# Block-diagonal start of the triangular inverses on VectorE, and the last expert block's rows added by a one-hot product

## What was changed

The 32x32 diagonal blocks of all 128 matrices (4 chunks, 8 heads, 4 blocks) are now inverted together ahead of the loop. For that TensorE makes the decays and the score products of each chunk once more in the setup (early_decays, early_products), VectorE masks the blocks, they go through DRAM so that each partition holds one 32x32 block, VectorE inverts them in 31 steps of two operations, and they go back through DRAM to their places. In the loop a chunk's inverse starts from these blocks, and LEVELS is 2. The order of the projections, the layer norm and the fetches around them is changed. At the end, the last expert block's rows aren't scattered: they stay in y_out and are added to each 128 rows of h by a one-hot matmul; h_rows is read after the scatter of the block before. The last block's activations are turned one part earlier and go to x_hi and x_lo.

```diff
+B0 = 32
+NB0 = C // B0
+LEVELS = 2
...
+        blocks = [t.rearrange("(i j h) (s t) -> i j s h t", i=NB0, j=NT, s=B0) for t in block_dram]
+        for j in range(NT):
+            sp.wait_ge(sem("early_blocks"), j + 1)
+            for i in range(NB0):
+                sp.dma_start(blocks[0][i, j], block_in[B0 * i:B0 * i + B0, j]).then_inc(sem("blocks_out"), 16)
+        sp.wait_ge(sem("blocks_out"), 16 * NT * NB0)
+        sp.dma_start(block_A.rearrange("p s t -> p (s t)"), block_dram[0]).then_inc(sem("blocks_in"), 16)
+        sp.wait_ge(sem("filled"), 10 + 3 * NF)
...
         sp.wait_ge(sem("sgu_out"), NF)
         sp.dma_start(w_out, w_out_d).then_inc(sem("w_out_in"), 16)
+        sp.wait_ge(sem("inverted"), B0 - 1)
+        sp.dma_start(block_dram[1], block_T.rearrange("p t c -> p (t c)")).then_inc(sem("blocks_out"), 16)
+        sp.wait_ge(sem("blocks_out"), 16 * (NT * NB0 + 1))
+        for i in range(NB0):
+            src = block_dram[1][i * NT * H:(i + 1) * NT * H, :].rearrange("m (t c) -> t m c", t=B0)
+            sp.dma_start(t_blocks[B0 * i:B0 * i + B0].rearrange("p j h c -> p (j h) c"), src).then_inc(sem("blocks_in"), 16)
...
+        def early_decays(j):
+
+            if j:
+                pe.wait_ge(sem("early_blocks"), j)
+            else:
+                pe.wait_ge(sem("kk_scaled"), NF)
+                pe.wait_ge(sem("emptied"), 10)
+            decays(sgN[:, j, :], 6).then_inc(sem("early_cw"), 1)
+
+        def early_products(j):
+
+            pe.wait_ge(sem("early_prep"), j + 1)
+            for h in range(H):
+                p0, n = HD * (h % 2), h // 2
+                m = pe.matmul(PS[:, 6 + h % 2, n * C:(n + 1) * C], f(early_b)[p0:p0 + HD, n, :], f(early_a)[p0:p0 + HD, n, :],
+                              start=True, stop=True, skip_group_check=True)
+            m.then_inc(sem("early_ab"), 1)
...
+        project_rows(0)
+        early_decays(0)
+        for j in range(NT - 1):
+            project_rows(j + 1)
+            early_products(j)
+            early_decays(j + 1)
+        pe.wait_ge(sem("w_rv_in"), 2 * 16 * KD)
+        project(w_r, 0)
+        early_products(NT - 1)
+        project(w_r, 1)
+        mix_positions(0)
+        project(w_r, 2)
+        mix_positions(1)
+        project(w_r, 3)
+        project(w_v, 0)
+        project(w_v, 1)
+        mix_positions(2)
+        project(w_v, 2)
+        mix_positions(3)
+        project(w_v, 3)
+        log_decays()
...
+        def early_exps(j):
+            act.wait_ge(sem("early_cw"), j + 1)
+            if j:
+                act.wait_ge(sem("early_prep"), j)
+            cw = PS[:, 6:8, :].rearrange("p a b -> p (a b)").rearrange("p (f c) -> p f c", f=NF)
+            nc.scalar.activation(f(early_ex), cw[:, :, C:2 * C], ACT.Exp)
+            nc.scalar.activation(f(early_inv), cw[:, :, 0:C], ACT.Exp, scale=-1.0).then_inc(sem("early_exps"), 1)
...
+        def early_blocks(j):
+
+            tokens = slice(j * C, (j + 1) * C)
+            dve.wait_ge(sem("early_exps"), j + 1)
+            nc.vector.scalar_tensor_tensor(f(early_a), kkT[:, :, tokens], -1.0, f(early_ex), ALU.mult, ALU.mult)
+            step(nc.vector.tensor_tensor(f(early_b), kkT[:, :, tokens], icT[:, :, tokens], ALU.mult))
+            nc.vector.tensor_tensor(early_b, early_b, early_inv, ALU.mult).then_inc(sem("early_prep"), 1)
+            dve.wait_ge(sem("early_ab"), j + 1)
+            for i in range(NB0):
+                rows_ = slice(B0 * i, B0 * i + B0)
+                got = PS[rows_, 6:8, :].rearrange("p q (n t) -> p n q t", n=NF)[:, :, :, B0 * i:B0 * i + B0]
+                below = cst[rows_, CST["below_block"]].rearrange("p (n q t) -> p n q t", n=1, q=1).broadcast_to([B0, NF, 2, B0])
+                m = nc.vector.tensor_tensor(block_in[rows_, j].rearrange("p (n q) t -> p n q t", q=2), got, below, ALU.mult)
+            m.then_inc(sem("early_blocks"), 1)
+
+        for j in range(NT):
+            early_blocks(j)
+
+        def invert():
+
+            dve.wait_ge(sem("blocks_in"), 16)
+            step(nc.vector.memset(block_T, 0.0))
+            step(nc.vector.memset(block_T.rearrange("p t c -> p (t c)")[:, 0:B0 * B0:B0 + 1], 1.0))
+            for k in range(B0 - 1):
+                n, m = B0 - 1 - k, k + 1
+                tmp = block_tmp[:, 0:n * m].rearrange("p (t c) -> p t c", t=n)
+                step(nc.vector.tensor_tensor(tmp, block_A[:, k, k + 1:B0].rearrange("p (t o) -> p t o", o=1).broadcast_to([P, n, m]),
+                                              block_T[:, k:k + 1, 0:m].broadcast_to([P, n, m]), ALU.mult))
+                nc.vector.tensor_tensor(block_T[:, k + 1:B0, 0:m], block_T[:, k + 1:B0, 0:m], tmp, ALU.add).then_inc(sem("inverted"), 1)
+                dve.wait_ge(sem("inverted"), k + 1)
+
+        dve.wait_ge(sem("sgu_in"), 96)
+        for j in range(NT):
+            dve.wait_ge(sem("emptied"), 10 + 2 * NF + j + 1)
+            step(nc.vector.bn_stats(bnst, vN[:, j, :]))
+            step(nc.vector.bn_aggr(bnag[:, 2 * j:2 * j + 2], bnst))
+        nc.vector.tensor_scalar(vr, bnag.rearrange("p (j t) -> p j t", t=2)[:, :, 1], LN_EPS, None, ALU.add).then_inc(sem("ln_var"), 1)
+        dve.wait_ge(sem("ln_rs"), 1)
+        for j in range(NT):
+            step(nc.vector.tensor_scalar(vN[:, j, :], vN[:, j, :], bnag[:, 2 * j:2 * j + 1], vr[:, j:j + 1], ALU.subtract, ALU.mult))
+            step(nc.vector.tensor_tensor(vN[:, j, :], vN[:, j, :], ln_rows[:, 0, :], ALU.mult))
+            nc.vector.tensor_tensor(vN[:, j, :], vN[:, j, :], ln_rows[:, 1, :], ALU.add).then_inc(sem("ln_done"), 1)
+
+        def position_gate(n):
+
+            dve.wait_ge(sem("sgu_mixed"), n + 1)
+            b4 = f(bs)[:, n:n + 1, :].broadcast_to([P, NT, C])
+            nc.vector.tensor_tensor(dT[:, 0, :].rearrange("p (j i) -> p j i", j=NT),
+                                    PS[:, 7, :].rearrange("p (j i) -> p j i", j=NT), b4, ALU.add).then_inc(sem("mix_read"), 1)
+            dve.wait_ge(sem("mix_read"), n + 1)
+            nc.vector.tensor_tensor(uT[:, n, :], dT[:, 0, :], uT[:, n, :], ALU.mult).then_inc(sem("sgu_out"), 1)
+            dve.wait_ge(sem("sgu_out"), n + 1)
+
+        mix(0, 0, 22)
+        mix(0, 1, 22)
+        position_gate(0)
+        mix(0, 2, 22)
+        position_gate(1)
+        invert()
+        mix(0, 3, 22)
+        mix(2, 0, 26)
+        position_gate(2)
+        mix(2, 1, 26)
+        mix(2, 2, 26)
+        position_gate(3)
+        mix(2, 3, 26)
+        dve.sem_inc(sem("v_mixed"), 1)
...
-            step = Chain(dve, sem("dve_inverse"), j * 2)
             for h in range(H):
                 dve.wait_ge(sem("ab"), j * H + h + 1)
                 nc.vector.tensor_tensor(am[:, h, :], PS[:, AB_BANKS[h % 4], :], cst[:, CST["mask"]], ALU.mult).then_inc(sem("am_done"), 1)
-                if h % 4 == 3:
-                    g = h // 4
-                    dve.wait_ge(sem("am_done"), j * H + h + 1)
-                    u4 = ub[:, 4 * g:4 * g + 4, :]
-                    l1 = cst[:, CST["lev1"]].rearrange("p (o t) -> p o t", o=1).broadcast_to([P, 4, C])
-                    i1 = ident.rearrange("p (o t) -> p o t", o=1).broadcast_to([P, 4, C])
-                    step(nc.vector.tensor_tensor(u4, am[:, 4 * g:4 * g + 4, 0:C], l1, ALU.mult))
-                    nc.vector.tensor_tensor(u4, u4, i1, ALU.add).then_inc(sem("u_init"), 1)
             for g in range(2):
-                dve.wait_ge(sem("t_turned"), j * 2 + g + 1)
-                nc.vector.tensor_copy(tb[:, 4 * g:4 * g + 4, :].rearrange("p h t -> p (h t)"), PS[:, 4 + g, :]).then_inc(sem("t_done"), 1)
-            for l in range(2):
-                grow(j, l)
+                t4 = tb[:, 4 * g:4 * g + 4, :].rearrange("p h (i c) -> p h i c", i=NB0)
+                mine = t_blocks[:, one(j), 4 * g:4 * g + 4, :].rearrange("p o h c -> p (o h) c")
+                dve.sem_inc(sem("wait_only"), 1)
+                nc.vector.tensor_tensor(t4, mine.rearrange("p h (o c) -> p h o c", o=1).broadcast_to([P, 4, NB0, B0]),
+                                        cst[:, CST["in_block"]].rearrange("p (h i c) -> p h i c", h=1, c=1).broadcast_to([P, 4, NB0, B0]),
+                                        ALU.mult).then_inc(sem("t_done"), 1)
+            grow(j, 0)
...
+        dve.wait_ge(sem("blocks_in"), 16 * (NB0 + 1))
...
-        sp.wait_ge(sem("y_added"), n1 * 16 + 16)
-        for j in range(NT):
-            sp.dma_start(h_rows[j], h_dram[j * P:(j + 1) * P, :]).then_inc(sem(f"h_in{j}"), 16)
+        sp.wait_ge(sem("split"), n1 * CH + CH)
+        sp.sem_inc(sem("wait_only"), 1)
+        sp.wait_ge(sem("y_added"), n1 * 16)
+        for j in range(NT):
+            sp.dma_start(h_rows[j], h_dram[j * P:(j + 1) * P, :]).then_inc(sem(f"x_in{j}"), 16)
...
-        for i in (n3, n2, n1):
+        for i in (n3, n2):
             store(i)
+            if i is n3:
+                pool.sem_inc(sem("wait_only"), 1)
```

(167 more changed lines are left out.)

166 lines of the change are left out of this document (78 added, 88 removed).

## What the kernel has to compute

```python
hn = rms_norm(h, norm1_g)
z_a, p_r, p_k, p_v = split(hn @ w_in)
y_a = u * (W_s @ LN(v) + b)            # u, v = split(gelu(z_a))
# rwkv, for each head, over the tokens t:
sa    = einsum('bhvk,bhk->bhv', state, -kk_t)
state = state * decay_t + sa * (kk_t * iclr_t) + v_t * k_t
y_t   = einsum('bhvk,bhk->bhv', state, r_t)
h = h + concat(y_a, y_b) @ w_out
h = h + moe(rms_norm(h, norm2_g))      # sum over 4 experts of gate * (clamped_swiglu(x @ w1 + b1) @ w2 + b2)
out = rms_norm(h, final_g)
```

## The kernel as it stood

| what | value |
|---|---|
| median of 3 runs | 1798.3 us (1792.63 to 1815.01) |
| profiled execution, its span | 1803.43 us, 1801.6 us |
| busy: TensorE, VectorE, ScalarE, GpSimd | 95%, 68%, 53%, 22% |
| TensorE busy in 50 to 100 us and in 100 to 135 us | 50.0 and 35.0 us |
| expert blocks | from 612 us on |
| granted clock in 282 to 318 us, in 318 to 340 us | 0.62, 1.00 |
| w_out, 4096 KB, issue to landing | 14.9 us |
| six levels: predicated copies L1086 in all | x48, 23.2 us busy, 113.4 us idle before them |

### One profiled run, no edit

The page is one execution under the profiler, slowest core; times in us unless marked ns, Lnnn a source line. Parts: engine busy times, 40 slices in busy tenths (PEclk is TensorE's granted clock), DMA queues, the critical chain, the costliest instruction groups (busy, mean ns, idle before and its releaser), DMA issues.

```text
span 1801.6 us, 23073 instructions
## 1 busy us (share of the span) xinstructions
PE 1709.2 (95%) x7962; PEld 1339.8 (74%) x7962; DVE 1216.2 (68%) x913; ACT 960.2 (53%) x795; POOL 402.4 (22%) x191
## 2 busy tenths in 40 slices
PE   7999999999997699999999999999999999999993
PEld 3445488887855478888888888888888888888882
DVE  2034433334123778998899889888988998898882
ACT  2200131322310256777776777667777767776671
POOL 1000101011010002233224222422332242224221
PEclk9999895867888599999999999999999999999996
DMA  8012200000033379999999999999999999999984
GB/s 339 0 29 84 56 2 0 0 0 0 1 121 132 117 299 375 386 385 386 385 382 385 383 394 381 385 382 383 384 388 385 385 382 383 391 383 385 382 340 118
DMA packets 94601, 471.78 MB, mean 262 GB/s; under 512 B 9485, under 2 KB 13197, under 8 KB 61742
## 3 DMA queue, kind: packets, MB, share of 16 engines
q1 hardware_dynamic: 83886, 436.66, 61.2%
q0 software_dynamic: 9360, 34.08, 7.2%
q10 hardware_dynamic: 1328, 0.67, 0.2%
HBM read 447.26 MB, written 24.12 MB: 262 GB/s over the span
## 4 chain that ended last, share of the span: by engine, by line
PE 63%; DVE 1%; DMA 1%; ACT 0%; issue 0%; POOL 0%; POOLq 0%; ACTq 0%; DVEq 0%
PE PS L1464 58%; PE PS L1438 3%; PE PS L1457 2%; DVE w_lo L1599 1%; DMA h_rows<-y_out,index_out 0%; DVE ring L1655 0%; DMA x_rows<-xn_rows,index 0%; DMA ring<-h_rows 0%; ACT w_hi L1523 0%; POOL stat L1425 0%; ACT x_hi L1530 0%; POOLq L1342 0%; DVE hid L1612 0%; DVE x_lo L1604 0%; DVE hid L1619 0%
## 5 line engine op out<-in xcount | busy, mean ns | idle before, releaser
L1599 DVE TENSOR_TENSOR w_lo<-ring,w_hi 128x2048 fp32r<-128x2048 f32 x384 | 853.9, 2285 | 83.0 <-ACT w_hi L1523 83.0
L1523 ACT ACTIVATE w_hi<-ring 128x2048 fp32r<-128x2048 f32 x384 | 710.1, 1912 | 39.6 <-issue 26.6
L1407 POOL DMA_INDIRECT h_rows<-y_out,index_out x32 | 298.9, 9342 | 436.8 <-ACT y_out L1547 436.8
L1464 PE MATMUL PS<-w_hi,x_hi 128*128 128x512 f32 x1024 | 279.3, 395 | 0.7 <-DVE w_lo L1599 0.7
L1464 PE MATMUL PS<-w_hi,x_lo 128*128 128x512 f32 x1024 | 276.3, 392 | 0.0
L1464 PE MATMUL PS<-w_lo,x_hi 128*128 128x512 f32 x1024 | 275.2, 391 | 0.0
L1464 PEld LDWEIGHTS PS<-w_hi,x_lo 128*128 128x128 f32 x1024 | 193.3, 189 | 41.5
L1464 PEld LDWEIGHTS PS<-w_lo,x_hi 128*128 128x128 f32 x1024 | 193.0, 189 | 41.3
L1464 PEld LDWEIGHTS PS<-w_hi,x_hi 128*128 128x128 f32 x1024 | 190.9, 189 | 40.1 <-DVE w_lo L1599 1.4
L1464 PE MATMUL PS<-w_hi,a_hi 128*128 128x512 f32 x512 | 161.6, 397 | 4.9 <-DVE a_lo L1608 4.9
L1464 PE MATMUL PS<-w_hi,a_lo 128*128 128x512 f32 x512 | 158.6, 391 | 0.0
(11 more groups left out here) (284 smaller groups left out, 1747.4 us busy)
## 6 DMA issues: line engine op xcount, KB each, us to landing
ring<-in_moe_w SPq DMA_DIRECT2D x384, 1024.0 KB, 7.9
ring<-in_w_in SPq DMA_DIRECT2D x8, 768.0 KB, 18.4
arena<-in_w_in SPq DMA_DIRECT2D x8, 512.0 KB, 11.5
arena<-in_w_out SPq DMA_DIRECT2D x1, 4096.0 KB, 14.9
x_t<-in_x SPq DMA_DIRECT2D x6, 512.0 KB, 5.7
ring<-h_rows SPq DMA_DIRECT2D x4, 512.0 KB, 5.3
out_rows<-ring SPq DMA_DIRECT2D x4, 512.0 KB, 2.6
icT<-in_x SPq DMA_DIRECT2D x2, 512.0 KB, 7.0
```

Of the source, the lines that this page charges most:

```text
L1407: nc.gpsimd.indirect_dma_start(h_dram, bass.IndirectOffsetOnAxis(index_out[:, :], 0), y_out[:, :], None, compute_op=ALU.add).then_inc(sem( ...
L1464: m = pe.matmul(out[:, q * 512:(q + 1) * 512], x, w[:, q * 512:(q + 1) * 512], start=start and x is hi and w is wh, stop=stop and w is wl, ...
L1523: nc.scalar.activation(w_hi[:, c % RING, :], ring[:, c % RING, :], ACT.Copy).then_inc(sem("high"), 5 if end else 1)
L1599: nc.vector.tensor_tensor(w_lo[:, s, :], ring[:, s, :], w_hi[:, s, :].bitcast(F32), ALU.subtract) \
```

## Expected

Bound taken: TensorE or its chain with other engines through the chunk loop, then TensorE in the expert blocks. Loop -85, end -15, setup +60 us sum to -40 us, or 1758 us; range 1735 to 1782 us.

## Measured

New time over old: 0.9622, so faster.

The kernel with the change takes 1726.5 us (median of 4 runs, 1722.93 to 1729.77) against 1795.5 us before: ratio 0.9622, 95% interval 0.9579 to 0.9666, 69 us less by the medians. It is outside the predicted range of 1735 to 1782 us, on the fast side.

The account below looks back on a forecast made before the run.

Parts of the forecast that it names:

- the masks and copies of the old start at 2 us a chunk: Chunk loop: dropping the old start's masks and copies saves some 2 us in each chunk.
- every removed level at its price at full clock: Chunk loop: four of six levels removed in each of four chunks, 4.8 us each, all of it chain: 77 us.
- the loop's gain: Chunk loop: 77 us of levels plus some 2 us a chunk for masks and copies, about 85 us saved.
- The setup: 60 us predicted: Setup: early products, fetch and norm, and the inverted blocks' return together give back about 60 us.
- The early decays and products: Setup: four at 3.5 us each, with some 2 us for each of three waits on VectorE, 20 us together.
- TensorE's standing still for fetch and layer norm: Setup: operands fetched after the block stores, only one projection as cover; TensorE stands still for about 20 us.
- the return of the inverted blocks behind the 4 MB of w_out: Before the first chunk: result queues behind w_out (14.9 us), returns in 128-byte pieces; delays that chunk some 18 us.
- The 25 us inversion: Setup: 62 small VectorE operations, some 25 us, lie mostly behind projections.
- The end: 15 us predicted: Last expert block: no 4.9 us wait for a_lo; 10.7 us scatter and reload give way to one-hot work: 15 us gained.
- The one-hot products: Kernel's end: eight one-hot matmuls and adds replace scatter and reload, about 7 us, partly behind each other.

## Looking back

### Why the prediction was wrong in size and right in direction

**What made the kernel faster.** The change takes four of six levels out of each chunk, 4.8 us each, and with them the mask operations (the start of the inverse, made between the two halves of the score copies), for which TensorE stood still and behind which it ran at half clock. Chunks 2 to 4 became 101.0 us shorter. Twelve levels at 4.8 us are 57.7 us of it. Nearly all of the rest, 43 us, is what the masks had cost by their place: with the masks and the transposes that read them moved behind the score copies in the kernel before, all six levels kept, the same three chunks became 41.8 us shorter in the profile (ratio of the times 0.9871). With the masks put back into the changed kernel these chunks became only 21.9 us longer (ratio 0.9800 against 0.9622): how much is put down to the masks depends on what follows them, and in the kernel before the first levels of a chunk ran in the low stretch too, at 8.8 and 7.5 us instead of 4.8 us.

**The step that failed: the masks and copies of the old start at 2 us a chunk, and every removed level at its price at full clock.** The prediction took the loop's gain as 77 us of levels plus 2 us a chunk, 85 us. It was 112 us in the profiles, which is most of what the forecast lacks. The term for the masks is about what they themselves last in the first chunk (0.69 us each). The level's 4.8 us was read between 318 and 334 us, where the clock was 1.00. In chunks 2 to 4 three things were on top. Two of the four masks of the second chunk took 1.63 us instead of 0.69 us, while GpSimd was busy 3.75 of the 4 us from 282 to 286 us; the other two, from 290.6 us on, when GpSimd did nothing, took 0.69 us. This agrees with the Trainium skill, SBUF — State Buffer, "Who interferes with whom", by which VectorE and GpSimd share a port pair under an exclusive lock. Then TensorE, busy for 1.26 us of the four from 286 to 290 us, went to 1.2 GHz for some 26 us. A fall of the clock behind a stretch of little work agrees in kind with the Trainium skill, TensorE: Matmul & The Clock Gate, Part 1, that "the default state is throttled, and activity releases the throttle"; that the clock stayed at 0.50 with TensorE busy 4.00 of each 4 us does not. And in that stretch the second and third of the levels came 8.8 and 7.5 us behind the one before instead of 4.8 us. The profile before had shown a mean clock of 0.62 from 282 to 318 us, but the sum held no term for it.

How long the low stretch lasts isn't explained here: it was 26 us in the second chunk of the kernel before, some 7 us in the third chunk of another execution with the same chunk loop, and about 9 us with the masks put back into the changed kernel, while TensorE shows as busy throughout. Nor is a long pause needed: in the first chunk of that other execution the clock fell behind pauses of 0.59, 0.41 and 0.57 us. So the runs show what the place of the masks costs in chunks 2 to 4, and that the low clock there comes and goes with it; what exactly brings the clock down stays open.

**The first chunk** gained 11.0 us instead of the four levels' 19: TensorE, having stood still for 7.6 us for the blocks, runs at 0.50 up to about 290 us. In the run with the gate's fetches moved ahead that low stretch was shorter, and the same chunk took 27.2 instead of 31.4 us.

**The setup: 60 us predicted, 46.7 us measured.** The early decays and products were put at 20 us and took 17.3 us; TensorE's standing still for fetch and layer norm was put at 20 us and took 19.0 us. With the fetches issued ahead of the last block stores that wait was 7.7 us, which confirms what it is made of. The step that was too dear is the return of the inverted blocks behind the 4 MB of w_out: 18 us predicted, 9.3 us measured, of which some 2 us are a wait for TensorE that was there before. From the issue of w_out at 246.2 us to the first score copy it is 20.9 us, but TensorE had work of its own until 260.9 us. The 25 us inversion was hidden behind projections, as predicted, but for 1.3 us that TensorE waited for VectorE right behind it. The blocks were inverted at 237.3 us and their store was issued only at 246.7 us, behind w_out, which is issued only once the spatial gate is done; no run moves that store.

**The end: 15 us predicted, 14.7 us measured.** With the change of the expert part alone in the kernel before, the stretch from the last block's products to the end took 30.0 us, as in the changed kernel, instead of 44.7 us. The one-hot products took 7.1 us as estimated. The whole-kernel time of that run (ratio 0.9957, 0.9914 to 1.0001) is too scattered to price it.

**Not predicted:** the output projection and router take 5.1 us more. VectorE waits 17.4 us instead of 14.1 us for the third tile of x, and the granted clock in the 10 us behind it (490 to 500 us) is 0.66, where the kernel before has 1.00 in the 10 us behind the same wait (550 to 560 us). Only the trace shows this; it wasn't tried by itself.

Taken with the measured terms the sum is -112 - 15 + 47 + 5 - 2 = -77 us, the difference of the two profiles. Against the forecast of -40 us that is 27 us from the loop and 13 us from the setup, less 3 us elsewhere. The timed medians differ by 69 us, since other executions of the kernel before lose less of their clock (1787 to 1793 us at a mean clock of 0.943 to 0.947, against 0.936 in the profiled one).

### What to carry to other kernels

Price an operation that sits between two halves of TensorE's work by what TensorE's pause behind it does to the granted clock, not by its own duration: compare the same stage in a chunk at 1.00 and in one at 0.50 (12.4 us against 20.2 us here), and ask whether the change removes the pause. Price the rest of the chunk at the clock that it ran at, too. One profile doesn't settle it, as the same chunk ran at 1.00 in one execution and at 0.50 in another. Such an operation can sometimes be moved behind the other half at no cost; here that, with the transposes that read it, was worth 23 us by the ratio. When a fetch is put behind another transfer's round trip only because of its place in a queue's program, count the whole round trip for whoever needs it: here it was 11 us of TensorE's standing still.

### What the runs showed of the hardware that wasn't expected

- The clock can fall while TensorE is shown busy without a gap. The kernel after, windows in its second chunk, where it runs products of 64 columns:

```profile
302.00:306.00 4.00, 4.00 (x40) 3.39 (x37) 3.47 (x7) 0.08 (x2) 0.00 (x0) 1.00 0.00 0
306.00:310.00 4.00, 4.00 (x22) 3.49 (x21) 0.00 (x0) 0.00 (x0) 0.00 (x0) 0.72 0.00 0
310.00:314.00 4.00, 4.00 (x17) 3.53 (x17) 1.25 (x4) 0.00 (x0) 0.00 (x0) 0.50 0.02 4
```

- It came back at 318 us in the kernel after and at about 282 us in the kernel before. What a pause soon after that does to it varies. In the second chunk of the profiles, pauses of 0.5 us between the score products and of 0.9 us before the second turn (the masks moved late) left it at 1.00, and 0.50 followed on pauses of 2.2 and 0.5 us behind one another (before) and of 3.7 us (masks put back). But in the first chunk of the run with the expert part alone, 0.50 followed on pauses of 0.59, 0.41 and 0.57 us, where the kernel before, with pauses of 0.22, 0.41 and 0.57 us at the same places, stayed at 1.00.
- Four GpSimd operations that build the one-hot rows, 128x128 each, take 10.9 us together, and the store behind them starts only when they are done.
